# A round's first step with transposes only: page values, page scores and new-row scores moved to the second step

## The diff under test

In a round's first step (`k == 0`) the first probabilities are transposed ahead of the K page, and page values, page scores and new-row scores leave that step. The second step (`s % KG == 1`, with `KG` = 4) makes the page scores, and the values of two pages instead of one. ScalarE's copies and VectorE's additions follow that order, and the loads of the V pages whose slot now comes free a step later are put later in the list.

```diff
-        G_NS, G_PTD, G_PTN, G_OS = 0, (4, 7, 8, 9), 5, 6
+        G_NS, G_PTD, G_PTN, G_OS = 1, (4, 7, 8, 9), 5, 6
...
+        def pages_at(s):
+
+            found = (s - 1 - V0, s - V0) if s % KG == 1 else () if s % KG == 0 else (s - V0,)
+            return [t for t in found if 0 <= t < PAGES]
...
-            loads.append((t + V0 - VR + 0.4, "V", t))
+            last = t - VR + V0
+            loads.append((last + (1.38 if last % KG == 0 else 0.4), "V", t))
...
# TensorE
+                    if now and k == 0:
+                        turn_probs(R, 0, 0)
                     if s < PAGES:
                         if sides_before[s]:
                             pe.wait_ge(s_side_read, sides_before[s])
                         turn_K(s)
-                    if now and k < 3:
+                    if now and 0 < k < 3:
                         turn_probs(R, k, 0)
...
-                    if V0 <= s < V0 + PAGES:
-                        page_values(s - V0)
                     if work and work[0] == "score":
                         side(s, *work)
-                    if 0 < s <= PAGES and s % KG == 0:
+                    if KG < s <= PAGES + 1 and s % KG == 1:
                         page_scores(s // KG - 1)
+                    for t in pages_at(s):
+                        page_values(t)
                     if now and k:
                         values(R, k - 1)
...
# ScalarE
+                    if now and k == 0:
+                        probs_out(R, 0, 0)
                     if s < PAGES:
                         act.wait_ge(s_Kh, s + 1)
...
-                    if now and k < 3:
+                    if now and 0 < k < 3:
                         probs_out(R, k, 0)
...
# VectorE: the new rows now behind the logits, ahead of the page rows
-                        if what == "score":
-                            dve.wait_ge(s_side, sides_before[s] + 1)
-                            new_rows(n)
-                        elif what == "sample":
+                        if what == "sample":
...
+                    if work and work[0] == "score":
+                        dve.wait_ge(s_side, sides_before[s] + 1)
+                        new_rows(work[1])
                     if s > KG and s % KG == 1 and s <= PAGES + 1:
                         page_rows(s // KG - 1)
```

## The computation

```python
def forget_attend(q, q_idx, k, v, fk, fq):
    s = jnp.einsum('bqhd,bkhd->bhqk', q, k, preferred_element_type=jnp.float32) * (HEAD_DIM ** -0.5)
    s = s + (jnp.transpose(fq, (0, 2, 1))[..., :, None] - jnp.transpose(fk, (0, 2, 1))[..., None, :])
    mask = jnp.arange(k.shape[1])[None, :] <= q_idx[:, None]
    s = jnp.where(mask, s, NEG)
    p = jax.nn.softmax(s, axis=-1)
    return jnp.einsum('bhqk,bkhd->bqhd', p.astype(v.dtype), v)
```

## The kernel as it stood

| | us |
|---|---|
| Time, median of 3 (1861.15 to 1863.18) | 1862.78 |
| Profiled execution, its own time | 1862.49 |
| Its span | 1860.8 |
| TensorE matmuls busy (PE), share of the span | 1760.6, 95% |
| TensorE weight loads busy (PEld) | 1467.3, 79% |
| VectorE busy (DVE) | 834.3, 45% |
| ScalarE busy (ACT) | 510.1, 27% |
| GpSimd busy (POOL) | 625.1, 34% |

### Profiler output for the unedited kernel

How to read it: one execution, slowest core, us unless ns; L and a number is a source line. 1 busy time by engine, 2 the same in 40 slices (tenths; PEclk the granted TensorE clock), 3 DMA queues, 4 the chain that set the end, 5 groups by cost and what they waited for, 6 DMA issues and landing times. The chain is left out here.

```text
span 1860.8 us, 34444 instructions
## 1 busy us (share of the span) xinstructions
PE 1760.6 (95%) x13824; PEld 1467.3 (79%) x13824; DVE 834.3 (45%) x1210; ACT 510.1 (27%) x985; POOL 625.1 (34%) x526
## 2 busy tenths in 40 slices
PE   5999999999998999979999999979999999999898
PEld 2899999999996776769999999946666666665585
DVE  2721613505445567552101001046776677666453
ACT  3310110101121222211000001026555555555411
POOL 2423223224248878522222223232221112212530
PEclk8999999999999999989999999999999999999999
DMA  9223323342156544325433345259999999997742
GB/s 343 92 80 118 95 96 95 96 146 74 45 201 221 192 139 145 120 61 134 120 87 84 92 152 160 109 188 325 328 328 318 336 327 323 332 333 260 251 128 74
DMA packets 202169, 332.66 MB, mean 179 GB/s; under 512 B 34977, under 2 KB 135994, under 8 KB 199651
## 3 DMA queue, kind: packets, MB, share of 16 engines
q1 hardware_dynamic: 172147, 288.24, 47.1%
q10 hardware_dynamic: 29864, 42.22, 6.4%
HBM read 285.95 MB, written 44.45 MB: 178 GB/s over the span
## 5 line engine op out<-in xcount | busy, mean ns | idle before, releaser
L86 POOL CAST w_hi_a<-w_raw_a 128x1024 fp32r<-128x1024 f32 (+1 forms) x129 | 136.7, 1060 | 676.1 <-PE ps L100 553.9
L100 PE MATMUL ps<-actH,w_hi_a 128*128 128x352 f32 x1656 | 362.4, 327 | 0.0
L100 PE MATMUL ps<-actH,w_lo_a 128*128 128x352 f32 x1656 | 357.3, 323 | 0.0
L100 PE MATMUL ps<-actL,w_hi_a 128*128 128x352 f32 x1656 | 356.8, 324 | 0.0
L88 POOL TENSOR_TENSOR w_lo_a<-w_raw_a,w_hi_a 128x1024 fp32r<-128x1024 f32 (+1 forms) x129 | 315.0, 2442 | 10.3
L100 PEld LDWEIGHTS ps<-actH,w_hi_a 128*128 128x128 f32 x1656 | 280.1, 189 | 13.6 <-issue 13.4
L100 PEld LDWEIGHTS ps<-actH,w_lo_a 128*128 128x128 f32 x1656 | 284.6, 188 | 0.0
L100 PEld LDWEIGHTS ps<-actL,w_hi_a 128*128 128x128 f32 x1656 | 281.5, 188 | 0.0
L2282 DVE COPY KT<-ps 128x512 f32<-128x512 f32 x128 | 88.1, 690 | 182.6 <-PE ps L1966 182.2
L1858 POOL TENSOR_SCALAR diag<-ident,rinv 128x128 f32<-128x128 f32 x128 | 75.6, 602 | 240.3 <-DVE rinv L2232 240.3
L1966 PE MATMUL ps<-ident,K 128*128 128x128 f32 x992 | 132.7, 278 | 14.9 <-PEq L154 5.6
(11 more groups left out here) (248 smaller groups left out, 2300.9 us busy)
## 6 DMA issues: line engine op xcount, KB each, us to landing
V<-in_cache_v_dram SPq DMA_DIRECT2D x128, 512.0 KB, 5.2
K<-in_cache_k_dram SPq DMA_DIRECT2D x124, 512.0 KB, 5.3
w_raw_a<-in_a_out_w_dram SPq DMA_DIRECT2D x48, 512.0 KB, 3.6
ada<-in_ada_w_dram SPq DMA_DIRECT2D x16, 1024.0 KB, 7.0
w_raw_a<-in_a_in_w_dram SPq DMA_DIRECT2D x32, 512.0 KB, 5.9
g_d<-g ACTq DMA_DIRECT2D x16, 528.0 KB, 2.7
mov_t<-g_d SPq DMA_DIRECT2D x16, 528.0 KB, 4.6
ada<-in_ada_w_dram SPq DMA_DIRECT2D x16, 512.0 KB, 4.9
```

The source lines that it names most:

```text
L86: pool.tensor_copy(high, raw).then_inc(w["hi_ready"], 1)
L100: mm = pe.matmul(acc[:, c, 0:CH], wt[:, j % SPL, k, :], act[:, k0 + k, c * CH:(c + 1) * CH], start=first and k == 0 and s == 0, stop=last ...
```

## Measured

The kernel now needs 0.71% more time.

The kernel with the change takes 1876.41 us (median of 4, 1874.36 to 1878.35); the kernel before, beside it, 1862.98 us. The ratio is 1.0071, with a 95% interval of 1.0057 to 1.0085: 13.4 us slower. The profiled execution took 1878.35 us.

The account below looks back on a forecast made before the run. TensorE was taken to bound the attention; waits of 13 us, less 7.5 saved, plus 2 for restarts and last rounds, made about 7.5 us slower: 1870 us, 8 times in 10 between 1862 and 1878.

Parts of the forecast that it names:

- TensorE bounds the stage: Attention, 1260 to 1700 us: TensorE busy 98.61 of 100 us, so waits opened and work saved there go into the time.
- The saving: First step: one pair of tile shape changes less, some 0.29 us in each of 26 rounds, about 7.5 us.
- The waits: First step's K turns wait for bank copies: 0.35 us in 13 rounds, 0.6 in 14 with probability transposes; 13 us.
- a lump of 2 us: Whole kernel: 2 us added for restarts and for the last rounds' second transposes waiting for the first copy.
- The last rounds: Rounds at the end: second transposes wait for the first copy; counted with restarts in 2 us.
- the bunched V loads keep their slack: Second step: V loads bunched there keep over a step of slack; no time was added for them.
- VectorE can absorb the rest: VectorE has more to do in a shorter first step, but the long second step absorbs it; no time added.
- The way to the other side: K bank copies end before TensorE asks, so only shape changes count: 1855 us; faster was given 0.16 overall.

## Looking back

### Why the prediction was right in its direction and low in its size

The main cause of the slowdown is TensorE waiting, in the first step of every round that turns a K page, for the copies out of the two PSUM banks that the page shares with the next one. The page values and page scores that used to run during those copies were moved to the second step. With the order of the work kept as changed, and only the first step's transposes spread over three banks instead of two, the kernel took 1858.83 us, 3.1 us less than the kernel before beside it, where the change took 13.4 us more. Rounds 1 to 26 of the attention, counted from 0, took 412.79 us instead of 429.27. The waits are thus worth 16.5 us there; without them the rounds are 5.5 us below the 418.30 us of before; the difference, 11.0 us, is most of the loss.

- **TensorE bounds the stage.** The prediction argued that every wait opened on TensorE goes into the time, because it was busy 98.61 of 100 us. It did: from 1400 to 1500 us the changed kernel was busy 95.95 of 100 us, at the full granted clock as before, and every round from 1 to 26 grew, by 0.3 to 0.6 us.
- **The saving.** It was put at 0.29 us a round, for one change of matmul shape into the 32-column page values and one out of the page scores. The saving is real and smaller: without the waits typical rounds were 0.26 and 0.19 us shorter than before (15.60 against 15.86 us where the first step also transposes a sample sequence's probabilities, 15.52 against 15.71 where not), 5.5 us in 26 rounds where 7.5 were forecast. The Trainium skill, in TensorEngine Tiling (Array Packing), section Tiling Modes, says that a change of the tiling mode, as opposed to a change of tile within one, drains the engine. The trace agrees: page scores and the values of two pages, all in one mode, take 1.85 and 0.86 us in a row, 2.71 together, where the kernel before needed 1.72 and twice 0.57, or 2.86.
- **The waits.** The two kinds were foreseen, with their engines: VectorE's 0.69 us copy in rounds without sample probabilities in the first step, ScalarE's two copies in the rounds with them. They were put at 0.35 and 0.6 us a round. As idle time of TensorE they came out so: 0.35 us for VectorE's copy, 0.29 and 0.24 us for ScalarE's two. But the rounds lost 0.46 and 0.86 us (with the change, less the same rounds with the transposes over three banks). The step that failed is this term's size: the restart behind each wait was left to a lump of 2 us for the whole kernel, but a group of transposes behind a wait cannot overlap with the group ahead of it. In the chain of waits eight took 1.06 to 1.09 us instead of 0.89, and four took 0.67 us instead of 0.44, once or twice in every round. Of the 16.5 us some 11.4 are idle time (13 rounds of 0.35 and 13 of 0.53), so about 5 us are an estimate of what the restarts cost.
- **The last rounds.** The prediction named the mechanism, the second head's transposes waiting for ScalarE's copy of the first head's once no page is left to turn, and put it into the same 2 us. It measured 3.6 us in the profiled execution, 2.2 of them in one round in which the clock fell as well; where the clock stayed up, with the transposes over three banks, that round was 0.65 us longer than before. With the old order put back from step 128 on, the kernel took 1871.83 us, 9.9 us more than the kernel before beside it and not 13.4, and the last five rounds were as before.
- **What was ruled out.** The prediction held that the bunched V loads keep their slack. With the page values and their loads moved alone, the rounds without new-row scores were as before to 0.02 us. That VectorE can absorb the rest held too: with the transposes over three banks its order is the changed one, and TensorE waited for it nowhere between 1290 and 1700 us. It is not so in every order: with the values alone moved, VectorE's 2.18 us row maximum ahead of the new-row scores held up the next K page, and every fourth round took 0.27 us longer.

The forecast of 1870 us was 6.4 us low, with the measured 1876.41 us inside its range of 1862 to 1878. The way to the other side that it named, copies that end before TensorE asks and 1855 us, did not happen on its own; with the transposes over three banks, which takes those waits away, the kernel came near that time with 1858.83 us. The 1.3 us that the profiled execution lost ahead of round 1 are scatter as far as the traces show: it was 2.0 us late when the first K page was turned, before any changed step, and round 0 closed anywhere between 1274.2 and 1280.4 us in the six profiled executions.

### What to carry to other kernels

Before work is moved away from between two uses of a PSUM bank, ask what it covers: here 2.3 us of matmuls hid a 0.69 us copy and cost nothing, and grouping them elsewhere saved 0.2 to 0.3 us a round and opened 0.5 to 0.9 us of waits. Count the restart behind a wait as well as the idle time, at about 0.2 us for a group of transposes in this case. If the regrouping is wanted for its own sake, give the second use another bank first: the bank of the page scores was idle in just that step. The Trainium skill, in PSUM — Partial Sum Buffer, section PSUM bank collisions raise a hardware error, has accesses to PSUM guarded by semaphores per bank and quadrant, which is why a free address in the same bank would not have removed the wait; no run here tried that.

### What the runs showed of the hardware that was not expected

TensorE's granted clock fell for some microseconds at the end of the stage, in some executions and not in others with the same order of work there. In the changed kernel TensorE was busy 1.47 of 3 us from 1710 us on, between waits of 0.77 us for ScalarE's copies, and then, in the busy times by stretch (clock, DMA share and GB/s last):

```profile
1710.00:1713.00 3.00, 1.47 (x20) 0.87 (x9) 1.38 (x4) 1.17 (x2) 2.72 (x5) 1.00 0.56 178
1713.00:1718.00 5.00, 5.00 (x56) 2.03 (x59) 3.40 (x9) 1.51 (x3) 0.45 (x1) 0.66 0.02 3
```

A mean of 0.66 lies between the two levels of 1.2 and 2.4 GHz, so part of this stretch ran at the lower. The page scores there took 2.90 us in the chain of waits, where other rounds show 1.85:

```profile
1714.40 2.90 PE ps L1990 x16
```

That round, number 27, took 15.48 us, and 15.49 with only the second half of the first step's K page in another bank, where the clock fell as well (0.80 and 0.86 in the two 5 us stretches from 1705 us). With the transposes over three banks, the same order and the same kind of waits, the clock stayed at 1.00 and the round took 13.88 us: the fall costs 1.6 us. With the page values alone moved it came in round 30 instead, at 0.68 between 1741 and 1746 us, again behind two waits of 0.77 us: 12.51 us, where the changed kernel, its clock at full speed, took 10.88. So it fell in three of the four profiled executions that have two such waits right behind each other, with nothing but transposes around them. In the kernel before, and with the old order put back from step 128 on, no two waits of 0.77 us come so close, and the clock was 1.00 from 1690 to 1760 us. That these waits bring the clock down is the likely reading and not shown by a run of its own; if it is right, short waits at the end of a stage can cost more than their own length, and not in every execution.
